# The GLA output gate moved from the token tiles to a channel-major stage, history scanned backwards, sample work spread out

### Which function is being tuned?

```
h = x @ w_in
gq, gk, gv, gg, g_lr, dq, dk, dv, gate_a, gate_b = split(h)
logd = log_sigmoid(g_lr @ w_gk_b + b_gk) / 16
S_t = exp(logd_t) * S_(t-1) + k_t v_t^T ;  o_t = q_t S_t       # 4 heads, dk 128, dv 256
o = o * rsqrt(mean(o*o) + eps) * gla_norm
o = o * silu(gg)                                                # the output gate
ya = o @ w_br_gla
yb = dilated_attention(rope(dq), rope(dk), dv) @ w_br_dil       # windows 128, 512, 2048
m = sigmoid(gate_a) * ya + sigmoid(gate_b) * yb
x = layer_norm(ALPHA * x + m @ w_out)
x = layer_norm(ALPHA * x + conv_ffn(x))
x = layer_norm(ALPHA * x + sigmoid(x @ w_ple_gate) * (pe @ w_ple_proj))
```

### What was edited?

- **Output gate.** `out_gate` leaves the GLA tiles. `norms` only scales by the normalizer (one tensor_scalar), and the turned output is stored ungated. At the head of the merge a new loop over 8 channel blocks and 5 token chunks projects gg channel-major, ScalarE applies Silu, and VectorE multiplies `onT` in place by gate and gla_norm. The weight comes in 8 slices through a double buffer, the first two loaded during GLA.
- **Turn out a tile later.** `onb` has two buffers. `turn_out(i - 2)` stands behind `turn_qk(i - 1)` in tile i, where the gate projection was, and both still use bank 7.
- **History backwards.** Tiles 0 to 46 are read from the newest to the oldest. The decay from a tile to the end of the history is carried as one row: it is written into partition 0 of `spb` (`row`), goes through the product `um1` with a matrix that adds it to all rows, and the new row is formed from the product's partition 0 (`carry`). So each tile's keys are decayed to the end of the history at once, the outer products of all 47 tiles pile up in PSUM banks 5 and 6 without an update by VectorE, and `ebl` is not needed. Instead there are for each tile a Ln over one partition on ScalarE and two operations over one partition on VectorE. The ring is (2, 3, 4, 7) until tile 47. Tile 47, whose tokens were part of block 11, has its own buffer `x47` and low-rank product.
- **Samples.** State updates (`STATE_AT`) and attention (`UNIT_AT`) are two things now: states after 16 tiles from 4 to 45, units after tiles 5, 10, ..., 45, 48, 50, 53, 55, 57, 59 and 61. Keys and values have their own memory. Queries are written for one sequence at a time (four copies); the states' masks are made after the state before. The samples' own projections follow tile 2.
- **Prefetches.** `wlr`, `wk`, `wgk`, `um` and `useg` are asked for when the last attention chunk has been projected. Token blocks have four buffers. The first slices of the gate's weight are loaded in GLA. `xr` has its own memory, and SP asks for it and for the first norm's parameters at the end of GLA. The second norm's parameters are loaded during up, the third's at the start of down. Attention's weights for window 512 are asked for two chunks later.

```diff
-        PR = (2, 3, 4, 5, 6)
+        PR = (2, 3, 4, 7)
+        PRO = (2, 3, 4, 5, 6)
+        STATE_AT = {4 + (b * 41) // 15: b for b in range(16)}
+        UNIT_AT = {i: b for b, i in enumerate([5, 10, 15, 20, 25, 30, 35, 40, 45, 48, 50, 53, 55, 57, 59, 61])}
...
             def decays(i):
                 pe.wait_ge(spb_ok, i)
+                if i != "s" and i < F0:
+                    pe.wait_ge(row_ok, i)
                 ps = PS.take(pe, ("um1", i), ring(i))
+                t_.matmul(ps[:, 0:512], um[:, 4 if i != "s" and i < F0 else 2 * ku + 1, :], spb[:, b, :], start=True, stop=True).then_inc(*PS.full(("um1", i)))
+                if i != "s" and i < F0:
+                    return
...
             def state(i):
+                if i == 0:
+                    held.extend(PS.take(pe, ("kvh", hp), (5 + hp,)) for hp in range(2))
...
+            def row(i):
+                dve.wait_ge(spb_ok, i)
+                    dve.wait_ge(DONE, ("um1", i - 1))
+                    v.tensor_copy(spb[0:1, i % 2, :], car[0:1, :]).then_inc(*row_ok.tick(i))
+            def carry(i):
+                dve.wait_ge(ebx_ok, i); dve.wait_ge(sv_ok, i); dve.wait_ge(row_ok, i)
+                v.scalar_tensor_tensor(car[0:1, :], PS[key][0:1, :], -16.0, sv[0:1, i % 2, :], op0=ALU.mult, op1=ALU.add).then_inc(*PS.done(key))
...
                 value(i)
                 if pf:
                     turn_qk(p)
-                if full(i):
-                    out_gate(i)
+                if i - 2 >= F0:
+                    turn_out(i - 2)
                 if pf:
                     own_scores(p)
...
         def pe_merge(pe):
+            for f in range(8):
+                pe.wait_ge(wgf_in[f % 2], f)
+                for c, (lo, hi) in enumerate(NCH):
+                    ps = PS.take(pe, ("og", f, c), ALL8)
+                    for k in range(8):
+                        ins = t_.matmul(ps[:, 0:hi - lo], wgf[:, f % 2, k, :], xcols(k, c), start=k == 0, stop=k == 7)
...
         def sp_out(sp):
-            over_merge(sp)
+            over_gla(sp)
```

More of the change, by code:

```diff
@@ L874, in low_rank @@
                 pe.wait_ge(gwk_in, 0)
-                ps = PS.take(pe, ("lr", c), PR)
+                ps = PS.take(pe, ("lr", c), PRO if c != "s" and c in (12, 13, 14, 15) else PR)
                 for k in range(8):
@@ L1051, in pe_gla @@
             p = NTL - 1
-            turn_qk(p); own_scores(p); outputs(p); state(p); turn_out(p)
+            turn_qk(p); turn_out(p - 1); own_scores(p); outputs(p); state(p); turn_out(p)
         def act_gla(act):
@@ L1190, in act_gla @@
                     state(p)
-                if i % 4 == 3 and i + 1 < NTL and i != PREP_AT + 1:
-                    low_rank(i // 4 + 1)
-                if pf:
-                    turn_out(p)
-                if i == PREP_AT + 1:
-                    low_rank("s"); gate("s"); value("s"); out_gate("s"); decays("s"); turn_qk("s")
-                    low_rank(i // 4 + 1)
+                if next_block(i) is not None and i != PREP_AT:
+                    low_rank(next_block(i))
+                if i == PREP_AT:
+                    low_rank("s"); gate("s"); value("s"); decays("s"); turn_qk("s")
+                    low_rank(next_block(i))
+                if i in STATE_AT:
+                    sample_state(STATE_AT[i])
                 if i in UNIT_AT:
@@ L1202, in act_gla @@
             p = NTL - 1
-            turn_qk(p); norms(p); state(p); turn_out(p)
-        GLR_BEFORE = {c: 4 * c - 1 for c in range(2, 16)}
-        GLR_BEFORE["s"], GLR_BEFORE[1] = PREP_AT + 1, "s"
+            turn_qk(p); turn_out(p - 1); norms(p); state(p); turn_out(p)
+        GLR_BEFORE = {c: 4 * c - 2 if c < 12 else 4 * c - 1 for c in range(2, 16)}
+        GLR_BEFORE["s"], GLR_BEFORE[1], GLR_BEFORE["x47"] = PREP_AT, "s", F0 - 1
         SPB_BEFORE = {i: ([i - 2] if i >= 2 else []) for i in range(NTL)}
-        SPB_BEFORE["s"] = [PREP_AT + 1]
-        SPB_BEFORE[PREP_AT + 3] = ["s"]
+        SPB_BEFORE["s"] = [PREP_AT - 1]
+        SPB_BEFORE[PREP_AT + 1] = ["s"]
         def dve_gla(dve):
@@ L1400, in act_merge @@
             over_gla(act)
+            for f in range(8):
+                for c, (lo, hi) in enumerate(NCH):
+                    n, i = hi - lo, (f * 5 + c) % 2
+                    before = divmod(f * 5 + c - 2, 5)
+                    key = ("og", f, c)
+                    act.wait_ge(FULL, key)
+                    if before[0] >= 0:
+                        act.wait_ge(gt_ok, before)
+                    a.activation(sga[:, i, 0:n], PS[key][:, 0:n], AF.Silu).then_inc(*PS.done(key))
+            act.wait_ge(gt_ok, (7, 4))
             for f in range(8):
@@ L1720, in sp_down @@
             load(0); load(1); load(2)
-            for n in range(4):
-                q.dma_start(out=lnpv[n], in_=lnp_d[2 + n:3 + n, :].partition_broadcast(128)).then_inc(*lnp2_in.tick("all" if n == 3 else n, 16))
+            for n in range(2, 4):
+                q.dma_start(out=lnpv[n], in_=lnp_d[2 + n:3 + n, :].partition_broadcast(128)).then_inc(*lnp3_in.tick(n, 16))
             for j in range(NDT):
```

397 lines of the change are left out of this document (226 added, 171 removed).

### Where does the old version spend its time?

How to read it: one execution, slowest core, us unless ns; L and a number is a source line. 1 busy time by engine, 2 the same in 40 slices (tenths; PEclk the granted TensorE clock), 3 DMA queues, 4 the chain that set the end, 5 groups by cost and what they waited for, 6 DMA issues and landing times.

```text
span 2638.3 us, 46170 instructions; the slowest of 8 cores (2611.5 to 2638.3 us)
## 1 busy us (share of the span) xinstructions
PE 2243.8 (85%) x16932; PEld 1207.8 (46%) x16932; DVE 1309.8 (50%) x2448; ACT 954.6 (36%) x1717; POOL 217.5 (8%) x229
## 2 busy tenths in 40 slices
PE   4988997885798999997889886899868999949996
PEld 2655665652354554454444443444334444414442
DVE  2676785762333343333333333233585666627775
ACT  1343232331222332232455554122245555514443
POOL 1000000000000000000000000000230000003332
PEclk8998998996899999998898897999899999979998
DMA  9546324217175777768200000510343322162221
GB/s 170 117 100 137 76 72 91 58 34 138 34 144 125 150 150 156 152 140 173 49 1 1 1 1 10 96 33 15 110 170 77 58 38 35 31 155 63 75 68 50
DMA packets 67759, 221.22 MB, mean 84 GB/s; under 512 B 6962, under 2 KB 30258, under 8 KB 58068
## 3 DMA queue, kind: packets, MB, share of 16 engines
q0 software_dynamic: 31968, 138.48, 29.7%
q1 hardware_dynamic: 35572, 79.80, 8.6%
HBM read 317.01 MB, written 39.70 MB: 135 GB/s over the span
## 4 chain that ended last, share of the span: by engine, by line
PE 70%; DVE 11%; issue 7%; DMA 7%; ACT 4%; DVEq 0%; POOL 0%; SPq 0%; ACTq 0%; POOLq 0%
PE ps L883 18%; PE ps L1599 12%; PE ps L1395 8%; PE ps L1747 5%; PE ps L487 3%; PE ps L480 3%; PE ps L891 3%; PE ps L1778 2%; PE ps L907 2%; PE ps L911 2%; DVE sb_rtmp L675 2%; DVE sb_rtmp L676 2%; DMA sb_onT<-vb 2%; ACT sb_P L625 2%; DMA sb_smp<-lnp 1%
## 5 line engine op out<-in xcount | busy, mean ns | idle before, releaser
L1599 PE MATMUL ps<-sb_xT,sb_r 128*128 128x512 bf16 x1408 | 308.0, 379 | 0.0
L883 PE MATMUL ps<-sb_r,sb_xT 128*128 128x512 bf16 x1024 | 282.7, 439 | 0.0
L480 PE MATMUL ps<-sb_xa,sb_aw 128*128 128x256 bf16 (+1 forms) x2048 | 228.0, 270 | 24.3 <-DMA sb_xa<-xa 22.5
L1237 DVE CAST sb_vb<-ps 128x512 bf16<-128x512 f32 x64 | 44.3, 691 | 387.3 <-PE ps L883 387.3
L480 PEld LDWEIGHTS ps<-sb_xa,sb_aw 128*128 128x128 bf16 x2048 | 188.5, 99 | 60.5 <-issue 31.9
L1599 PEld LDWEIGHTS ps<-sb_xT,sb_r 128*128 128x128 bf16 x1408 | 137.1, 98 | 161.3 <-issue 0.7
L883 PEld LDWEIGHTS ps<-sb_r,sb_xT 128*128 128x128 bf16 x1024 | 107.4, 110 | 204.6 <-issue 128.1
L883 PE MATMUL ps<-sb_wkq,sb_xT 128*128 128x512 bf16 x648 | 154.8, 382 | 11.1 <-DVE sb_vb L1237 11.1
L487 PE MATMUL ps<-sb_aw,sb_xa 128*128 128x512 bf16 x576 | 138.3, 384 | 25.9 <-DVE sb_rtmp L676 25.8
L1283 DVE SCALAR_TENSOR_TENSOR sb_Sst<-sb_Sst,sb_eblT,ps 128x256 f32<-128x256 f32 x256 | 106.0, 476 | 65.7 <-PE ps L952 65.7
L1395 PE MATMUL ps<-sb_xT,sb_wm 128*128 128x512 bf16 x512 | 122.5, 383 | 11.6 <-DMA sb_wm<-wm 11.6
(11 more groups left out here) (249 smaller groups left out, 3769.7 us busy)
## 6 DMA issues: line engine op xcount, KB each, us to landing
sb_xT<-xg POOLq DMA_DIRECT2D x16, 1024.0 KB, 10.4
sb_onT<-ka POOLq DMA_DIRECT2D x16, 1024.0 KB, 9.8
sb_onT<-va POOLq DMA_DIRECT2D x16, 1024.0 KB, 15.0
sb_r<-wu POOLq DMA_DIRECT2D x22, 512.0 KB, 5.1
sb_xa<-xa POOLq DMA_DIRECT2D x8, 1280.0 KB, 11.9
sb_onT<-kb POOLq DMA_DIRECT2D x16, 640.0 KB, 17.6
sb_onT<-vb POOLq DMA_DIRECT2D x16, 640.0 KB, 20.4
sb_aw<-wdil POOLq DMA_DIRECT2D x9, 1024.0 KB, 31.0
```

Of the source, the lines that this page charges most:

```text
L480: ins = t_.matmul(ps[:, a * 256:a * 256 + n], w[0][:, k, (2 * qd + a) * 128:(2 * qd + a + 1) * 128], src(k), start=k == 0, stop=k == 7)
L883: ins = t_.matmul(ps[:, 0:512], x_of(i, k), w(k), start=k == 0, stop=k == 7)
L1599: ins = t_.matmul(ps[:, 0:n], wu[:, f % 2, k, col:col + 128], xcols(k, c)[:, 0:n], start=k == 0, stop=k == 7)
```

### How long did it take before?

| | |
|---|---|
| Median of 3 runs | 2789.69 us |
| Lowest, highest | 2630.66, 2930.21 us |
| The profiled execution | 2639.3 us |
| Its span on the slowest core | 2638.3 us |
| TensorE busy | 2243.8 us (85%) |
| VectorE, ScalarE, POOL busy | 1309.8, 954.6, 217.5 us |
| Chain that ended last, on TensorE | 70% |
| Mean granted TensorE clock | 0.925 of full speed |

### Faster or slower?

The edit saved 5.6% of the run time.

The changed kernel takes **2491.3 us** (median of 4 runs, 2489.0 to 2493.8). Against the kernel before in comparable runs the ratio is 0.944, interval 0.9405 to 0.9476. Some runs of the kernel before were disturbed and are left out of that ratio, so it isn't the quotient of the medians shown. Profiled execution against profiled execution, 2639.3 became 2490.7: 148.6 us gained where 189 were forecast. The result lies in the range, 1 us outside the own case's part of it (2390 to 2490).

What follows compares the result with a forecast made beforehand. GLA was taken as bound by TensorE's instruction list plus its waits. Gains of 24 + 143 + 51.6 - 51.5 + 7 + 12 + 3 = 189 us took 2639.3 to 2450, range 2390 to 2580.

Steps and rivals of the forecast that it cites:

- own case: Whole kernel: the forecast's main case, 189 us gained for 2450 us, with 2390 to 2490 as its part; chance 0.63.
- rival (a): Full tiles, some history: new short waits let the clock fall, 60 us more than the main forecast, 2510 us; chance 0.18.
- I add 12 for time at the lower clock: History: 12 us added to the 467.5 us sum for lowered clock, within a forecast of 484 instead of 627.0.
- the 4 given: History: 4 us allowed for states that follow each other after two tiles.
- 4.54: History and full tiles: 4.54 us for each sample unit, nine units in the history and seven in the full tiles.
- Full tiles: Full tiles: 336.4 us instead of 388.0, gain 51.6, including 12 us for the lower clock.
- Attention: Attention: a gain of 3 us taken between -10 and +13.
- thin out: Attention: VectorE's 13.2 us of waits for stores behind weights would thin out, though weights come later beside other stores.
- Entry: Entry into GLA: earlier loads let TensorE start at 606.5 instead of 630.5, gain 24 us.
- Out: Out: with xr there VectorE starts about 1867.5 instead of 1874.72, gain 7 us.
- Down: Down: VectorE's 42.72 us wait for parameters shortens, wd late next; gain 12 us, bounds 10 and 22.
- Spreading: History: the old spreading of units priced at 11 us, plus 20 us for late loads.

Runs made afterwards that it cites:

- the decays': Changed kernel with the decays put ahead of the turned output in the full tiles; ratio to the kernel before 0.931, profiled execution 2463.9 us.
- the late row's experiments: Changed kernel with the carried row written four times instead of once, each copy waiting for the one before; 2540.9 us, ratio 0.961.
- the kernel without the wait: Changed kernel whose unit sums take the tile of ones, so don't wait for VectorE's masks (samples' attention not computed); 2436.9 us, ratio 0.922.
- the undone version: Changed kernel with wlr, wk, wgk, um and useg asked for only when attention has ended, token blocks still early; 2503.1 us, ratio 0.948.
- the load-order kernel: Changed kernel with first wu slices asked for ahead of the first norm's last addition, and pT, then wpp, ahead of wpg; 2492.1 us, ratio 0.940.
- six small moves: Changed kernel with scores, decays and low rank ahead, both load edits, and the samples' output turned at tile 47; 2376.2 us, ratio 0.9005.
- the kernel with scores ahead: Changed kernel with a sample unit's scores issued ahead of the tile's key projection, its sums behind it; 2431.9 us, ratio 0.919.

### Why was the prediction right, and where it was wrong?

**Own case and rivals.** The mechanism of the forecast held: in GLA, at its entry, in the merge, in out and in down each part came with its sign; attention's did not. GLA's plain tiles came out to 0.1 us. The plain history tile was forecast at 7.63 and is 7.63; full tiles at 14.62 and are 14.54 to 14.57, with a wait of 1.25 for 1.30; the gate takes 60.9 for 61.1 and merge's first product follows at once; the row costs nothing. Its single copy takes 0.42, not the 0.63 I took from the earlier trace rows. The chance of 0.63 for my own case was too high though: the result lies between it (2450) and rival (a) (2510), and (a)'s mechanism, short waits that let the clock fall, is what holds most of the missing time. It was priced in the wrong place. Rival (a) looked at the new 1.30 us waits in front of `turn_out`, and these are innocent, as the decays' and the late row's experiments show; the falls stand behind the units.

**The step that failed: the history's "I add 12 for time at the lower clock".** On the cores shown the history is 34.6 us shorter once the masks' waits are covered; 7.1 of these are the waits, so 27.5 is clock. I took the falls to go with the waits that go, and the trace before seemed to bear that out: 5 slow logits behind 14 units, three of them in tiles with further pauses. But I read one row, the 1.12 behind the unit with 1.45 us of waiting at 1130.23, as the rule. With the values counted too, the clock fell behind 9 of the 16 units of that same core, so the row spoke for less than half of them. The changed kernel has fewer pauses in its unit tiles, only the 0.57 to 1.25 us in front of the sums, and falls behind nearly every one. That this wait sets off most of the falls is shown; why it did so less often before, where the states' products and a pause of 1.45 stood between keys and scores, is not. The rest of the overrun of 25: clock 15.5 over the 12, masks 7.1, 4.5 for `onb` at the end of tile 46 (a wait I had not listed), states' casts 3 over the 4 given, other small waits 3; on the other side a unit's products take 3.65, not 4.54 (which held the 0.57 of waiting for masks as well), 8 less for nine.

**Full tiles** came out right (336.7 for 336.4) by luck: three errors cancel. Clock cost 21, not 12 (the 32.1 us that covering the masks saved there, less 11 of waits). A unit's products cost 3.65, not 4.54 (18.22 less 14.57 in the kernel without the wait), seven of them 6 less. The waits for masks were 14.7 for seven units, for which I had 17.5, 3 less.

The rule of the Trainium skill that the prediction weighed (TensorE: Matmul & The Clock Gate, "A second HAM failure mode: psum-queue depth-cycling"), that short idle spells between groups can make the clock swing, agrees with the trace behind units, where a pause of 0.57 us went with a tile of 10.95 for 7.63, though what is late there is a mask and not a bank. Elsewhere the trace differs: 15 waits of 1.25 between transposes of 128 columns in the full tiles, and 36 of some 0.9 between products of 512 columns in front of the late `um1`, left the logits behind them at 1.12.

**Attention**: +3 forecast, -9.2 measured. The step that failed is "thin out": I counted the stores that would no longer stand behind weights, and not what the same megabytes meet two chunks later. The bound of -10 just held it on the cores shown; the median of the eight cores went from 601.3 to 611.8.

**Entry**: 22.8 of 24 on the profiled cores, but the worth of that prefetch is 11, by the undone version. I read the gap off one core and took it for the kernel's: on the other seven it was 12.1 to 17.7.

**Out** brought 2.4 of 7: VectorE started early as forecast, but the wait for the first wu went from 3.73 to 6.98 on the cores shown, and from 4.3 to 5.1 as the median of eight. GpSimd asks for it behind its additions; the load-order kernel shows that an earlier place in the order takes back 1.4. **Down** came as forecast, 12.4 for 12, with the late next one that was named (wd, 9.7 us) in the trace. **Spreading**: the 20 for late loads and 11 for crowding were there in the trace before (the 22.58 of the earlier trace rows), but moving seven units into the full tiles cost as much as it brought.

### To carry to other kernels

Where a stage runs at a lowered clock, list the tiles with a slow first product and look at what stands right ahead of them: a pause of 0.57 us beside short products cost 3.3 us in the tile behind it here, while 0.95 between products of 512 columns, or 1.25 between transposes of 128 columns, cost just itself. Cover such a pause with independent work of the same tile (here the keys' projection between a unit's scores and sums); six small moves in the order of work brought 115 us here, three quarters of what the whole restructuring did. And take a gap's size from all cores of a profile, not from the slowest.

### What was not expected of the hardware?

- The clock's dependence on what stands beside a pause: 0.57 us amid 3.7 us of products of 16 to 64 columns, and the next logits took 2.07; the same products without a pause in front of the sums, 1.12; 0.95 us amid products of 512 columns, 1.12; 1.25 us amid transposes of 128 columns, 1.12. And it isn't steady: logits and values were slow behind 9 of 16 units before, with the same 0.57 us in front of the sums, and behind 15 of 16 after, and 1.76 in front of a state's products behind some tiles and not behind others. What decides is open.
- A copy over one partition by 512 took 0.42 us, an Ln over one partition 0.63, the same as over 128.
- Attention ended up to 23 us apart on the cores of one execution (607.1 and 630.1 in the kernel with scores ahead), where the late ones show a granted clock of 0.76 to 0.79 between 60 and 180 us. The cause stays open.
